# RMSNorm statistics of up to four token tiles taken together in a two-layer encoder trunk

**Profile.** The page is one execution under the profiler, slowest core; times in us unless marked ns, Lnnn a source line. Parts: engine busy times, 40 slices in busy tenths (PEclk is TensorE's granted clock), DMA queues, the critical chain, the costliest instruction groups (busy, mean ns, idle before and its releaser), DMA issues.

```text
span 1479.2 us, 23481 instructions; the slowest of 8 cores (1472.0 to 1479.8 us)
## 1 busy us (share of the span) xinstructions
PE 1368.3 (93%) x7728; PEld 707.8 (48%) x7728; DVE 931.5 (63%) x1471; ACT 459.4 (31%) x965; POOL 226.9 (15%) x322
## 2 busy tenths in 40 slices
PE   3587899999999999997999999989999999999995
PEld 2355545454544545453444444544444444444563
DVE  5577656565666656565867766855656555665677
ACT  4556411212111121584222224851111111111154
POOL 5310021120202112030122120022021110201000
PEclk9789999999999999998999999999999999999998
DMA  9710130221303032121031220042130211302023
GB/s 279 252 46 6 33 115 28 87 72 43 115 1 114 27 89 68 48 80 36 16 99 49 66 86 1 2 139 87 47 115 29 86 57 58 115 20 67 1 115 142
DMA packets 48295, 108.59 MB, mean 73 GB/s; under 512 B 3833, under 2 KB 17273, under 8 KB 48178
## 3 DMA queue, kind: packets, MB, share of 16 engines
q1 hardware_dynamic: 45874, 98.71, 21.8%
q0 software_dynamic: 2304, 8.39, 1.7%
HBM read 97.30 MB, written 9.79 MB: 72 GB/s over the span
## 4 chain that ended last, share of the span: by engine, by line
PE 82%; ACT 6%; DVE 5%; issue 3%; DMA 2%; POOL 1%; SPq 0%; ACTq 0%; DVEq 0%; POOLq 0%
PE ps L236 82%; ACT hb L351 2%; DMA stage<-w_up 1%; DMA psbb<-psb 1%; ACT hb L371 1%; ACT yo L351 1%; PE ps L380 1%; ACT sd L354 1%; DVE dTs L451 1%; DVE X L468 1%; DVE X L607 1%; POOL X L244 1%; POOL W L320 0%; ACT r L498 0%; DVE X L518 0%
## 5 line engine op out<-in xcount | busy, mean ns | idle before, releaser
L236 PE MATMUL ps<-hT,W 128*128 128x512 bf16 (+2 forms) x4160 | 737.7, 334 | 33.3 <-DVE hT L383 15.5
L236 PEld LDWEIGHTS ps<-hT,W 128*128 128x128 bf16 x4160 | 385.3, 99 | 371.6 <-issue 51.0
L236 PE MATMUL ps<-W,aT 128*128 128x512 bf16 x2368 | 529.4, 380 | 4.3 <-DVE aT L501 2.5
L501 DVE TENSOR_TENSOR aT<-ps,r 128x512 bf16<-128x512 f32 (+2 forms) x384 | 212.6, 559 | 355.6 <-ACT r L498 355.3
L518 DVE TENSOR_TENSOR X<-ps,X 128x512 f32<-128x512 f32 (+1 forms) x592 | 398.2, 687 | 60.6 <-PE ps L236 58.6
L498 ACT ACTIVATE r<-ps 128x512 f32<-128x512 f32 (+2 forms) x384 | 186.9, 492 | 736.6 <-PE ps L236 715.9
L236 PEld LDWEIGHTS ps<-W,aT 128*128 128x128 bf16 x2368 | 231.4, 98 | 277.1 <-issue 8.7
L320 POOL TENSOR_SCALAR W<-stage,gcolsb 128x512 bf16<-128x512 f32 x128 | 89.2, 711 | 738.4 <-PE ps L236 568.1
L236 PE MATMUL ps<-W,gT 128*128 128x512 bf16 x288 | 73.4, 394 | 18.1 <-DVE gT L578 10.2
L607 DVE TENSOR_TENSOR X<-ps,X 128x512 f32<-128x512 f32 x144 | 89.2, 679 | 0.0
L327 POOL TENSOR_SCALAR W<-stage 128x1024 bf16<-128x1024 f32 x64 | 66.9, 1048 | 135.9 <-DMA stage<-w_down 85.4
(11 more groups left out here) (47 smaller groups left out, 391.0 us busy)
## 6 DMA issues: line engine op xcount, KB each, us to landing
stage<-w_up SPq DMA_DIRECT2D x64, 512.0 KB, 4.4
stage<-w_down SPq DMA_DIRECT2D x64, 512.0 KB, 4.0
stage<-w_cin SPq DMA_DIRECT2D x24, 512.0 KB, 4.4
y<-yo SPq DMA_DIRECT2D x18, 512.0 KB, 2.6
X<-xin POOLq DMA_DIRECT2D x16, 512.0 KB, 16.9
stage<-w_cout SPq DMA_DIRECT2D x8, 512.0 KB, 4.0
X<-xin SPq DMA_DIRECT2D x2, 512.0 KB, 8.4
wpf<-w_pool SPq DMA_DIRECT2D x1, 1024.0 KB, 10.4
```

The lines of the kernel that those rows point to most:

```text
L236: return lambda: nc.tensor.matmul(out, lhsT, rhs, start=start, stop=stop)
L501: S.op("dve", (lambda bank=bank, rb=rb, fb=fb: nc.vector.tensor_tensor(out=aT[abuf][:, fb, 0:N], in0=ps[bank][:, 0:N], in1=r_sb[rb][:, 0:N ...
```

**Starting point.**

| what | value |
|---|---|
| time, median of 3 (range) | 1480.12 us (1478.97 to 1481.09) |
| the profiled execution | 1482.08 us |
| its spans, eight cores | 1472.0 to 1479.8 us |
| PE busy (page) | 1368.3 us, 93% of a span of 1479.2 us |
| DVE busy | 931.5 us, 63% |
| ACT busy | 459.4 us, 31% |
| POOL busy | 226.9 us, 15% |
| chain that ended last, by engine | PE 82%, ACT 6%, DVE 5%, issue 3%, DMA 2%, POOL 1% |

**Task.**

```python
def rmsnorm(x, g):
    xf = x.astype(jnp.float32)
    y = xf * lax.rsqrt(jnp.mean(xf * xf, axis=-1, keepdims=True) + EPS)
    return (y * g.astype(jnp.float32)).astype(x.dtype)

def sqrelu_mlp(h, w_up, w_down):
    a = jax.nn.relu(h @ w_up)
    return (a * a) @ w_down

for i in range(2):                       # D = 1024, D_FF = 4096
    h = rmsnorm(x, norm_mix[i])
    x = x + (pool_mixer(h) if i == 0 else conv_mixer(h))
    x = x + sqrelu_mlp(rmsnorm(x, norm_mlp[i]), w_up[i], w_down[i])
return rmsnorm(x, norm_final)
```

**Modification.** Outside the first chunk, `make_batch_hooks` takes up to four consecutive pending tiles of the same norm and row count. Each hook does one tile's Square; the last one also does one Ln and one Exp over the tiles' columns, and then puts one scaling per tile on POOL (`gpsimd.tensor_scalar`) in place of ACT's scaled copy. `force_flush`, which stands at the head of stage 1 of every group in a sub-layer's first chunk, now first empties both hook lists. The first chunk's hooks for part A stay single ones.

```diff
+    def make_batch_hooks():
+        if not pend:
+            return []
+        items = [pend.pop(0)]
+        while pend and len(items) < NHB and pend[0][1] == items[-1][1] and pend[0][0] == items[-1][0] + 1 \
+                and TR[pend[0][0]] == TR[items[0][0]]:
+            items.append(pend.pop(0))
...
+        def a1(t):
+            def f():
+                b = nxt("hb", NHB)
+                bs.append(b)
+                col = ni * NT + t
+                S.op("act", lambda: nc.scalar.activation(out=hb[b][0:R, :], in_=X[0:R, t, :], func=AF.Square,
+                                                         accum_out=ss[0:R, col:col + 1]),
+                     reads=[("X", t, 0), ("X", t, 1)], writes=[("hb", b), ("st", col)])
+            return f
+
+        def fin():
...
+            S.op("act", lambda: nc.scalar.activation(out=sd[0:R, c0:c1], in_=ss[0:R, c0:c1], func=AF.Ln,
+                                                     bias=epsb[0:R, 0:1], scale=1.0 / D),
+                 reads=keys + ["eps"], writes=keys)
+            S.op("act", lambda: nc.scalar.activation(out=rs[0:R, c0:c1], in_=sd[0:R, c0:c1], func=AF.Exp,
+                                                     scale=-0.5),
+                 reads=keys, writes=keys)
+            for (t, _ni), b in zip(items, bs):
+                col = ni * NT + t
+                S.op("pool", (lambda t=t, b=b, col=col: nc.gpsimd.tensor_scalar(
+                    out=hb[b][0:R, :], in0=X[0:R, t, :], scalar1=rs[0:R, col:col + 1], scalar2=1.0,
+                    op0=ALU.mult, op1=ALU.mult)),
+                    reads=[("X", t, 0), ("X", t, 1), ("st", col)], writes=[("hb", b)])
+                inflight.append((t, b))
+
+        hooks = [a1(t) for (t, _ni) in items]
+        last = hooks[-1]
+        hooks[-1] = lambda: (last(), fin())
+        return hooks
...
     def force_flush(g):
+        while hookB:
+            run_hookB()
+        while hookA:
+            run_hookA()
         if not (any(t in GRP[g] for (t, _b) in inflight) or any(t in GRP[g] for (t, _ni) in pend)):
             return
...
-            hookA[:] = [doA_one] * nA
-            hook_mode[0] = "up" if ci == 0 else "split"
+            if ci == 0:
+                hook_mode[0] = "up"
+                hookA[:] = [doA_one] * nA
+            else:
+                hook_mode[0] = "split"
+                hookA[:] = make_batch_hooks()
```

More of the change, by code:

```diff
@@ L658, in doA_one @@
             inflight.append((t, emit_normA(t, ni)))
+    def make_batch_hooks():
[5 more added lines that the diff above has]
+            items.append(pend.pop(0))
+        ni = items[0][1]
+        R = TR[items[0][0]]
+        bs = []
+        def a1(t):
[8 more added lines that the diff above has]
+        def fin():
+            c0 = ni * NT + items[0][0]
+            c1 = c0 + len(items)
+            keys = [("st", c) for c in range(c0, c1)]
+            S.op("act", lambda: nc.scalar.activation(out=sd[0:R, c0:c1], in_=ss[0:R, c0:c1], func=AF.Ln,
[15 more added lines that the diff above has]
+        return hooks
     def doA(k):
```

**Estimate beforehand.** PE was taken to bound the kernel except at the start, the end and the two changes of sub-layer, where waits go through ACT. The terms, -15 + 5 + 5 = -5 us, gave 1475 us, range 1466 to 1485.

**Outcome.** New time over old: 0.9968, so close to no change.

| | time, us | ratio to before, 95% interval |
|---|---|---|
| before, beside it | 1480.3 (median of 16) | |
| changed kernel | 1477.82 (median of 15) | 0.9968 (0.9958 to 0.9977) |
| its profiled execution | 1474.25, spans 1466.0 to 1472.7 | |

The change is worth about 4.7 us, 0.32%.

What follows compares the result with a forecast made beforehand.

Steps and rivals of the forecast that it cites:

- ACT bounds the two changes of sub-layer and its relief closes most gaps: At both changes of sub-layer: moving 37 scaled copies to POOL about halves ACT's work per group, winning about 15 us.
- 20 at most: Ceiling on the gain from PE's gaps and clock falls: some 20 us, about half at each change of sub-layer.
- tile 0's scaling would hold back the first conv chunk's casts and PE would wait about 5 us: First change: POOL, working in order, starts the load near 606, ends near 632; PE waits about 5 us for scalings behind.
- whole batches and flushed transposes cost 2 us at one change and 3 at the other: At both changes: tiles wait for their batch, transposes precede the matmuls that covered them; about 2 and 3 us lost.
- the flush in the first chunk costs 3 us: First chunk: each flush removes the cover of the up projection's first block, about 3 us in all; single norms stay on ACT.
- the clock gives about as much back: Whole kernel: the clock's losses and the start's were taken to roughly cancel, so neither enters the sum of -5 us.

**Why the prediction was right.**

The forecast was 1475 us, 5 us down; measured were 4.7 us down (ratio 0.9968, 0.9958 to 0.9977), 1475.6 us. **The main cause of the gain is that the scaled copies ahead of the conv mixer and of the second MLP left ACT for POOL; the main cause of its being small is that the reordered flush and POOL's in-order list give most of it back.** With those copies alone put on POOL, tile by tile, the kernel takes 1465.54 us, a ratio of 0.9900. With the batch and the flush kept and the copies put back on ACT it takes 1480.69 us, a ratio of 1.0001. So the named purpose of the change, statistics of several tiles in one Ln and one Exp, brings nothing in all once the flush that came with it is paid.

Below, the first change of sub-layer is the last chunk of the first MLP and the conv mixer's first chunk taken together, the second is the conv's last chunk and the second MLP's first; their times are medians of eight cores in one profiled execution. The steps of the forecast, one by one:

- **That ACT bounds the two changes of sub-layer and its relief closes most gaps, 15 us, about half at each: right in kind, too small.** With the copies alone on POOL the kernel won 4.1 us at the first change (154.5 to 150.4) and 11.6 at the second (154.8 to 143.2). The 4.1 are what is left after POOL's late start, which the forecast counted apart; with the load of weights moved ahead of tile 0's scaling, the changed kernel is 11.3 us below the old one at the first change (143.2). Added up from these two runs the relief is worth some 23 us, an estimate, and the forecast had 15, and 20 at most. POOL is not the only way to it at the first change: with the batch, the flush and the copies on ACT it took 148.0 us, against 148.9 with the copies on POOL. At the second it took 155.7 against 147.7.
- **That tile 0's scaling would hold back the first conv chunk's casts and PE would wait about 5 us: right.** The forecast had the casts start near 606 us and end near 632; in the trace they ran from 613 to 635, later by the late first chunk. Moving that load ahead of tile 0 shortened the last chunk of the first MLP by 5.7 us, of which 3.5 are the wait seen in the trace; a granted clock of 0.66 over the next 5 us goes with most of the rest. The Trainium skill, "Trainium Architecture — The Big Picture", Inside one NeuronCore, says that each engine runs its own instruction stream and meets the others only at semaphores; the trace agrees: the casts began at 613 us behind tile 0's scaling and at 584 us when they stood ahead of it, though they need nothing of tile 0.
- **That whole batches and flushed transposes cost 2 us at one change and 3 at the other: right at the second, wrong at the first.** Against the copies alone on POOL, flush and batch cost 4.5 us at the second change (143.2 to 147.7: 3.0 the flush, 1.5 the batch) and won 1.6 at the first (150.4 to 148.8, in the run with no flush in the first chunk), 2.9 in all and not 5.
- **That the flush in the first chunk costs 3 us, and that the clock gives about as much back: too small, and not given back.** It costs 5 us by the ratios (0.9968 to 0.9934 once it is left out there) and 6.7 to 8.0 by the stages (203.9 us, against 197.2 before and 195.9 with it left out). At one place in the trace its transposes wait 3.3 us for ACT's copy where a block of the up projection had left 0.7 of that wait. The mean granted clock of the eight cores was 0.977 before and 0.974 after, so in all the clock gave nothing back.

Put together by stages, 23 us won, less 5.7 for POOL's late start, 4.5 for flush and batch at the second change and 6.7 in the first chunk, leave 6, near the 5.8 by which the last residual add came earlier (1468.3 to 1462.5 us). So the sum came out right partly by luck: the gain was wider than forecast by some 8 us, and the first chunk dearer by about as much.

The merged Ln and Exp should count for little, though no run took them apart: in the changed kernel an Ln over four columns takes 298 ns and one over one column 294, so four tiles save three pairs of some 0.5 us, 1.5 us of ACT per batch, against 4.6 us for the four copies. The Trainium skill, "ScalarE: Activation LUTs", What ACT_TABLE_LOAD costs, gives an activation with a pointer bias about 280 ns and 0.833 ns more per element; the trace agrees with the nearly constant time.

What stays open: the parts do not simply add. With the copies on ACT the batch is worth 11.7 us on top of the flush (1492.35 us with the flush alone, 1480.69 with both); with the copies on POOL it is worth 0.8 us at the first change and costs 1.5 at the second. Which part of the batch (the Squares ahead of the copies, the merged pair, or hooks that no longer find all four buffers taken) helps ACT so much was not taken apart. Nor was a batch without any flush tried: the hooks would then write buffers that earlier transposes have still to read.

**What to carry to other kernels.**

Ask of each stage, not of the whole, which engine ends the chain there: ACT was busy 31% of the time and yet set the pace in two stretches of some 60 us, and moving 37 copies off it was worth 1%. Before work goes to an idle engine, look at what stands behind it and ahead of it in that engine's list; one early instruction that waits for data can hold back a whole load. And try the parts of a change one at a time: here one part alone brought 15 us, the whole 4.7.

**What the runs showed of the hardware.**

POOL scales 128x1024 float32 to bf16 by a per-row factor in 1142 ns (mean, in the changed kernel), as fast as ACT's copy with 1151; a slower POOL had been a possible price, and there was none. A gap of PE of 3.5 us was followed by 5 us at a mean granted clock of 0.66, between the levels of 1.2 and 2.4 GHz that it mixes; with the gap gone the stage was 5.7 us shorter, not 3.5. On the one core whose clock did not fall after its gap there (3.2 us) the stage took 76.0 us, on the other seven 77.9 to 78.9.
